# Selection scores of an attention step: high and low query rows stacked in one stationary operand

**Profiler page.** The page is one execution under the profiler, slowest core; times in us unless marked ns, Lnnn a source line. Parts: engine busy times, 40 slices in busy tenths (PEclk is TensorE's granted clock), DMA queues, the critical chain, the costliest instruction groups (busy, mean ns, idle before and its releaser), DMA issues. The chain is left out here.

```text
span 2493.8 us, 40234 instructions
## 1 busy us (share of the span) xinstructions
PE 2285.6 (92%) x15950; PEld 2053.3 (82%) x15950; DVE 1305.5 (52%) x2960; ACT 948.2 (38%) x1911; POOL 514.0 (21%) x877
## 2 busy tenths in 40 slices
PE   6999988999999999859779886999999999999999
PEld 6999977777777778648767664769999999989998
DVE  5123137767667767733477686453333333355555
ACT  4124115545445545422266565112222222144444
POOL 0000004333324332200177574100000000001110
PEclk9999999999999999869699897999999999999999
DMA  4124636645446443197110002321111111122223
GB/s 132 51 69 168 242 110 217 211 156 175 156 153 209 163 145 120 39 272 248 35 60 5 9 7 76 121 74 51 42 50 42 50 42 44 57 76 81 78 69 115
DMA packets 213285, 263.10 MB, mean 106 GB/s; under 512 B 32386, under 2 KB 180098, under 8 KB 203746
## 3 DMA queue, kind: packets, MB, share of 16 engines
q1 hardware_dynamic: 194376, 157.61, 20.8%
q0 software_dynamic: 18752, 103.37, 12.0%
HBM read 202.76 MB, written 65.05 MB: 107 GB/s over the span
## 5 line engine op out<-in xcount | busy, mean ns | idle before, releaser
L1453 PE MATMUL f<-hH,wH 128*128 128x352 f32 x1056 | 341.5, 323 | 5.2 <-DVE wL L1339 5.2
L1453 PE MATMUL f<-hL,wH 128*128 128x352 f32 x1056 | 339.1, 321 | 0.0
L1453 PE MATMUL f<-hH,wL 128*128 128x352 f32 x1056 | 338.8, 321 | 0.0
L2406 ACT CAST a_XTH<-cpt 64x256 fp32r<-64x256 f32 (+1 forms) x576 | 201.5, 350 | 198.1 <-PE cpt L2613 187.5
L2523 DVE TENSOR_TENSOR a_XTL<-cpt,a_XTH 64x256 fp32r<-64x256 f32 (+1 forms) x576 | 230.4, 400 | 27.0 <-ACT a_XTH L2406 18.4
L1468 PE MATMUL f<-wdH,aH 128*128 128x256 f32 (+1 forms) x792 | 225.1, 284 | 5.3 <-DVE aL L1391 4.6
L1468 PE MATMUL f<-wdH,aL 128*128 128x256 f32 (+1 forms) x792 | 224.3, 283 | 0.0
L1468 PE MATMUL f<-wdL,aH 128*128 128x256 f32 (+1 forms) x792 | 224.2, 283 | 0.0
L587 POOL TENSOR_SCALAR a_Pr<-a_Pr,a_cf 128x640 f32<-128x640 f32 (+7 forms) x128 | 204.3, 1614 | 73.2 <-DVE a_cf L731 73.1
L2628 PE MATMUL cph<-a_XTH,a_w1H 128*128 128x512 f32 x512 | 215.3, 421 | 0.0
L2628 PE MATMUL cph<-a_XTL,a_w1H 128*128 128x512 f32 x512 | 204.0, 398 | 0.0
(11 more groups left out here) (459 smaller groups left out, 5402.5 us busy)
## 6 DMA issues: line engine op xcount, KB each, us to landing
v_s<-a_X SPq DMA_DIRECT2D x32, 512.0 KB, 6.6
raw<-in_w_in POOLq DMA_DIRECT2D x12, 1024.0 KB, 5.9
a_V<-v_s SPq DMA_DIRECT2D x6, 2048.0 KB, 14.3
raw<-in_w_gate SPq DMA_DIRECT2D x22, 512.0 KB, 3.8
raw<-in_w_val SPq DMA_DIRECT2D x22, 512.0 KB, 3.8
wraw<-in_w_down SPq DMA_DIRECT2D x44, 256.0 KB, 3.5
z_tok<-stage SPq DMA_DIRECT2D x48, 128.0 KB, 3.6
a_akq<-hq SPq DMA_DIRECT2D x32, 192.0 KB, 5.5
```

Of the source, the lines that this page charges most:

```text
L1453: last = nc.tensor.matmul(bank[3 * a + n][:, 0:w], wp[:, a, k, :], hp[:, k, c0:c0 + w], start=(k + part == 0), stop=(k == KD - 1 and part ...
L2406: nc.scalar.copy(turned(XTH, u, s, k, g, a), split(bank(at, k)[:], u, k, g, a)).then_inc(h_ready, 1)
```

**Timings so far.**

- time, median of 3 runs: 2494.36 us (2493.5 to 2501.58)
- the profiled execution's own time: 2495.57 us
- its span: 2493.8 us
- TensorE busy, share of the span: 92%
- VectorE / ScalarE / GpSimd busy: 52% / 38% / 21%
- mean granted TensorE clock: 0.96
- score matmuls (L2654): 3 x 64, from 390.1 to 1008.0 us
- bank copies of the scores (L2397): 16, median 568 ns
- window 600 to 650 us, busy TensorE / VectorE / ScalarE: 47.28 / 37.04 / 28.56 us
- granted TensorE clock in that window: 1.00

**Computes.**

```python
def slc_attend(q, ks, vs, idx, sel_ok, qpos):
    ...
    def block(xs):
        ...
        s = jnp.einsum('bqgrd,bqgnd->bqgrn', qb, kg) * (NSA_DK ** -0.5)
        p = masked_softmax(s, ok[:, :, :, None, :])
        return jnp.einsum('bqgrn,bqgnd->bqgrd', p, vg)
```

```python
def compress_rows(rows, pe, w1, w2):
    ...
    proj = jnp.einsum('bnsgd,psdh->pbngh', ch, w1)
    bias = jnp.einsum('psd,psdh->ph', pe, w1)
    h = proj[0, :, 0:n_blk] + bias[0]
    for p in range(1, CMP_PARTS):
        h = h + proj[p, :, p:p + n_blk] + bias[p]
    return jnp.einsum('bngh,hd->bngd', jax.nn.silu(h), w2)
```

**Patch.** The stationary operand for the scores gets the high rows of the queries in columns 32 to 63 and the low rows in columns 96 to 127 of one tile that is 160 wide. One 128-wide matmul on the high keys gives high x high in the lower half of the bank and low x high in the upper half; one 64-wide matmul on the low keys adds high x low to the lower half. So two matmuls of 512 columns stand where three stood, and two steps fill the bank. ScalarE copies the upper half (64 partitions) to `sx`, VectorE adds the lower half to it, and the transfer to `s_x` then takes 64 rows, 32 times instead of 16. The waits of `score` and `blocks` on `s_kept` follow.

```diff
@@ -2072,7 +2072,7 @@
         X = [sb(f"X{i}", [P, 2, 4, 512]) for i in range(3)]
         XTH, XTL = (sb(n, [P, 2, 2, NG, 258], F32R) for n in ("XTH", "XTL"))
         KTH, KTL = (sb(n, [P, 2, 512], F32R) for n in ("KTH", "KTL"))
-        qpH, qpL = (sb(n, [P, 2, 7 * 32], F32R) for n in ("qpH", "qpL"))
+        qp = sb("qp", [P, 2, 5 * 32], F32R)
         hs = sb("hs", [P, 2, 2, NG, 256])
         w2 = sb("w2", [P, 2, 2, DK])
         bias = sb("bias", [P, 4])
@@ -2082,7 +2082,7 @@
         pe2, idx = keep["pe2"], keep["idx"]
         qblk = sb("qblk", [P, DB, 32])
         q_raw = sb("q_raw", [P, R, DT])
-        sx = sb("sx", [P, 2, 512])
+        sx = sb("sx", [64, 2, 512])
         kvc = sb("kvc", [P, 2, 512])
         akq = sb("akq", [P, 4, 3, P])
         vin = sb("vin", [P, 4, P])
@@ -2112,7 +2112,7 @@
         w_in, q_in = sem("w_in"), sem("q_in")
         x_in = [consts_sb["soft"][f"p3_x_in{i}"] for i in range(3)]
         row_ready, row_kept, bias_ready, bias_kept, q_ready = (sem(n) for n in ("row_ready", "row_kept", "bias_ready", "bias_kept", "q_ready"))
-        xt_clear = sem("xt_clear")
+        xt_clear, lq_kept = sem("xt_clear"), sem("lq_kept")
         w1H_ready, w1L_ready = sem("w1H_ready"), sem("w1L_ready")
         t_ready = [sem(f"t_ready{i}") for i in range(3)]
         h_ready, l_ready, kt_ready, mm_ready = (sem(n) for n in ("h_ready", "l_ready", "kt_ready", "mm_ready"))
@@ -2288,7 +2288,7 @@
 
             def scores(n):
                 sp.wait_ge(s_kept, n + 1)
-                sp.dma_start(scratch["s_x"][n // 2, 4 * (n % 2):4 * (n % 2) + 4].rearrange("s r x -> (s r) x"), sx[:, n % 2, :]).then_inc(s_out2[n % 2], 16)
+                sp.dma_start(scratch["s_x"][n // 4, 2 * (n % 4):2 * (n % 4) + 2].rearrange("s r x -> (s r) x"), sx[:, n % 2, :]).then_inc(s_out2[n % 2], 16)
 
             def blocks_out(u):
                 sp.wait_ge(c_kept, u + 1)
@@ -2320,10 +2320,8 @@
                     values(j)
                 elif at % 2 == 1 and j < TILES + 4:
                     prompt_rows(j - TILES)
-                if u < DB and s == 4:
-                    scores(2 * u)
-                if u >= 1 and s == 0:
-                    scores(2 * u - 1)
+                if at % 2 == 0 and 2 <= at <= PAIRS:
+                    scores(at // 2 - 1)
                 if u >= 1 and s == 5:
                     blocks_out(u - 1)
                 if at % 2 == 0 and at >= 2:
@@ -2337,7 +2335,7 @@
             out(NN - 1)
             states_out(NN - 1)
             for i in range(2):
-                sp.wait_ge(s_out2[i], 16 * DB)
+                sp.wait_ge(s_out2[i], 16 * (PAIRS // 4))
                 sp.wait_ge(c_out[i], 16 * (DB // 2))
             for i in range(3):
                 sp.wait_ge(v_out[i], 16 * len(range(i, TILES, 3)))
@@ -2390,11 +2388,11 @@
                                                 ACT.Silu, bias=bias[:, 2 * k + m:2 * k + m + 1])
                 last.then_inc(hs_ready, 1)
 
-            def keep_scores(n):
-                act.wait_ge(s_ready, 4 * (n + 1))
+            def keep_low_queries(n):
+                act.wait_ge(s_ready, 2 * n + 2)
                 if n >= 2:
                     act.wait_ge(s_out2[n % 2], 16 * (n // 2))
-                nc.scalar.copy(sx[:, n % 2, :], st[:]).then_inc(s_kept, 1)
+                nc.scalar.copy(sx[:, n % 2, :], st[64:P, :]).then_inc(lq_kept, 1)
 
             def high_parts(at, k):
                 u, s = at // NS, at % NS
@@ -2424,10 +2422,8 @@
             exponentials(0)
             for at in range(LAST):
                 u, s = at // NS, at % NS
-                if u < DB and s == 4:
-                    keep_scores(2 * u)
-                elif u >= 1 and s == 0:
-                    keep_scores(2 * u - 1)
+                if at % 2 == 0 and 2 <= at <= PAIRS:
+                    keep_low_queries(at // 2 - 1)
                 for k in range(2):
                     if at + 1 < LAST:
                         high_parts(at + 1, k)
@@ -2532,9 +2528,13 @@
             def queries(u):
                 if u >= 2:
                     dve.wait_ge(s_ready, NS * (u - 1))
-                nc.vector.tensor_copy(qpH[:, u % 2, 96:128], qblk[:, u, :]).then_inc(qp_ready, 1)
+                nc.vector.tensor_copy(qp[:, u % 2, 32:64], qblk[:, u, :]).then_inc(qp_ready, 1)
                 dve.wait_ge(qp_ready, 2 * u + 1)
-                nc.vector.tensor_tensor(qpL[:, u % 2, 96:128], qblk[:, u, :], qpH[:, u % 2, 96:128].bitcast(F32), ALU.subtract).then_inc(qp_ready, 1)
+                nc.vector.tensor_tensor(qp[:, u % 2, 96:128], qblk[:, u, :], qp[:, u % 2, 32:64].bitcast(F32), ALU.subtract).then_inc(qp_ready, 1)
+
+            def keep_scores(n):
+                dve.wait_ge(lq_kept, n + 1)
+                nc.vector.tensor_tensor(sx[:, n % 2, :], sx[:, n % 2, :], st[0:64, :], ALU.add).then_inc(s_kept, 1)
 
             nc.vector.memset(XTH[:].bitcast(F32), 0.0)
             nc.vector.memset(XTL[:].bitcast(F32), 0.0).then_inc(xt_clear, 1)
@@ -2544,8 +2544,7 @@
             nc.vector.memset(attT[:], 0.0)
             nc.vector.memset(keep["hg_ss"][:], 1.0)
             nc.vector.memset(ones[:], 1.0)
-            nc.vector.memset(qpH[:].bitcast(F32), 0.0)
-            nc.vector.memset(qpL[:].bitcast(F32), 0.0)
+            nc.vector.memset(qp[:].bitcast(F32), 0.0)
             nc.vector.memset(qblk[:], 0.0).then_inc(q_ready, 1)
             dve.wait_ge(q_ready, 1)
             dve.wait_ge(xt_clear, 1)
@@ -2572,6 +2571,8 @@
                 n = at // 2
                 if at + 1 < LAST:
                     low_parts(at + 1, 0)
+                if at % 2 == 0 and 2 <= at <= PAIRS:
+                    keep_scores(at // 2 - 1)
                 if u >= 1 and s == 4:
                     keep_blocks(u - 1)
                 if at + 1 < LAST:
@@ -2643,16 +2644,21 @@
                 pe.wait_ge(kt_ready, at + 1)
                 if at == 0:
                     pe.wait_ge(row_kept, 1)
-                elif s % 4 == 0:
-                    pe.wait_ge(s_kept, at // 4)
+                elif s % 2 == 0:
+                    pe.wait_ge(s_kept, at // 2)
                 if u >= 1 and s == 4:
                     pe.wait_ge(c_kept, u)
                 if s == 0:
                     pe.wait_ge(qp_ready, 2 * u + 2)
-                at0 = 96 - 32 * (s % 4)
-                for part, (q, keys) in enumerate(((qpH, KTH), (qpL, KTH), (qpH, KTL))):
-                    last = nc.tensor.matmul(st[:], q[:, u % 2, at0:at0 + P], keys[:, at % 2, :], start=(s % 4 + part == 0), stop=(s % 4 == 3 and part == 2))
-                last.then_inc(s_ready, 1)
+                at0 = 32 - 32 * (s % 2)
+                both = lambda **flags: nc.tensor.matmul(st[:], qp[:, u % 2, at0:at0 + P], KTH[:, at % 2, :], **flags)
+                rest = lambda: nc.tensor.matmul(st[0:64, :], qp[:, u % 2, at0:at0 + 64], KTL[:, at % 2, :], start=False, stop=False)
+                if s % 2 == 0:
+                    both(start=True, stop=False)
+                    rest().then_inc(s_ready, 1)
+                else:
+                    rest()
+                    both(start=False, stop=True).then_inc(s_ready, 1)
 
             def blocks(u):
                 n = 256 if u < DB else NCP
@@ -2660,7 +2666,7 @@
                 if u == 0:
                     pe.wait_ge(w_in, 16)
                 if u < DB:
-                    pe.wait_ge(s_kept, min(2 * u + 3, 2 * DB))
+                    pe.wait_ge(s_kept, min(4 * u + 6, 4 * DB))
                 else:
                     pe.wait_ge(c_kept, DB)
                 for g in range(NG):
```

**Effect.** Run time went up by 0.52%.

The changed kernel takes 2510.72 us (median of 10 runs, 2505.32 to 2520.03); the kernel before, timed beside it, 2497.58 us (10 runs, 2493.5 to 2504.04). The ratio is 1.0052 (95% interval 1.0036 to 1.0067): 13 us slower. The profiled execution has a span of 2507.4 us, 13.6 us more than before.

A forecast was written before the change was run, and what follows sets the result against it. The prediction took TensorE at full clock to bound the kernel where the change acts; -15 (matmuls) + 14 (waits of the blocks) + 3 (operand width) = +2 us gave 2496 us, range 2486 to 2504.

The forecast's parts named there:

- The sum counted idle time at its own length: Compression stage: TensorE's clock at full rate, the blocks' waits not made up; -15 + 14 + 3 = +2 us.
- TensorE is the bound there, and one matmul less in each of 64 steps is worth 64 x 0.23 = 15 us: Score matmuls in the compression: one of 512 columns, 0.23 us, falls away in each of 64 steps, 15 us less.
- The 64-wide operand costs 3 us: Score matmuls: width switches of 0.1 us, one or two in every odd step, cost 3 to 5 us; 3 taken.
- Seven waits of 2 us at the blocks, 14 us: Fifth step, seven of eight rows: blocks need the same bank and wait 2 us for VectorE's add, 14 us more.
- An even step without blocks hides the add: Ordinary even step: VectorE's add would be out by 622.4, before the scores come at 623.17.

The follow-up runs named there:

- the late release alone: Kernel before, three score matmuls kept; in seven fifth steps VectorE copies the whole bank behind the next step's first low parts, instead of ScalarE early: 2526.46 us, ratio 1.0117.

**Why the prediction was wrong.**

It forecast 2496 us, in a range of 2486 to 2504, no change most likely; measured were 2510.72 us against 2497.58 us. The main cause of the measured slowdown is that the second-layer matmuls of the compression (the blocks), seven times, wait 1.0 to 2.8 us for VectorE's add, 14.4 us in all, and that TensorE's clock halves after three of these waits. Both are shown. In the kernel before, with its three score matmuls, the bank's copy was given to VectorE behind the low parts in just those seven steps: it took 2526.46 us against 2496.56. In the changed kernel, the add was put ahead of the scan's weighing products in those steps: it took 2484.46. And with TensorE kept at work in each of the seven waits by eight matmuls whose results nothing reads, and the add as late as ever, it took 2502.32.

- **The sum counted idle time at its own length: wrong, and this is the step that failed.** The clock had no term in it. The prediction took the clock for full and said that TensorE is never idle there for more than about half a microsecond but for issue. Yet behind 2.2, 2.4 and 2.8 us of idle TensorE its granted clock fell to half for some 7 to 10 us, 11.9 us lost in the trace (an estimate from the granted clock of the windows). With the wait filled by eight matmuls each time, the clock stayed at 1.00 behind all seven and the time was 8.4 us less, though the blocks started about as late. The trace of before had the sign of it, a wait of 1.3 us for the scan's states and half clock behind it:

```profile
913.89 1.85 PE L2748 MATMUL chg<-a_vsel,a_KEtd 32*128 32x512 f32 x2 [1.31 <-DVE a_S L2503]
```

```profile
916.00:920.00 4.00, 4.00 (x13) 0.50 0.00 0
```

- **TensorE is the bound there, and one matmul less in each of 64 steps is worth 64 x 0.23 = 15 us: right in the beat, too high in the sum.** The score matmuls are one start of 0.23 us fewer in each step. But the 32 steps in which the scan's products follow became only 3.0 us shorter together, against 7.6 us for the other 32: some 10.6 us in all. Once the blocks waited for nothing the kernel was 12 us faster than before. Why the products end no sooner behind fewer score matmuls was not found.
- **The 64-wide operand costs 3 us: wrong.** The starts of the score matmuls and of the work behind them are as far apart as before (0.31, 0.24 and 0.33 us). The 0.1 us that had been put down to the width stands there without a change of width too. The term was 3 us too high.
- **Seven waits of 2 us at the blocks, 14 us: right in number and sum.** The trace has 7 waits with 14.4 us in all; that they are uneven, 1.0 to 2.8 us, was not foreseen, and evened out. They arise since VectorE takes its instructions in order: the add has to sit behind the weighing products and low parts of the step. The Trainium skill (TensorE: Matmul & The Clock Gate, "Architectural detail: the array is 16× 32×32, not 1× 128×128") says that ScalarE and VectorE are strictly first in, first out; the trace agrees: the add starts at 499.43, when the low parts begun at 497.67 are through, though ScalarE's half was ready at 496.2.
- **An even step without blocks hides the add: right.** No wait of the score matmuls for the add appears in the list of waits.

The account, by the two traces: -10.6 (matmuls) +14.4 (waits of the blocks) +11.9 (clock behind them) = +15.7 us; measured in the stage +15.4, over the whole kernel +13. The forecast was +2: it had 4.4 us too much saved, 3 us too much for the width, and nothing for the clock.

**What to carry to other kernels.**

When a change moves the release of a shared buffer to another engine, look for the user of it that comes soonest, not for the usual one: 25 of 32 releases were hidden here, and the seven with a second user of the bank decided the time. Put such a release ahead of work that nobody awaits yet. And where TensorE is the bound at full clock, price an idle stretch at its length plus what half clock may cost behind it (here behind waits of 1.3 us and of more than 2); for the blocks that added 11.9 us to 14.4 in one trace, and 18.8 to 14.7 with the late release alone. A matmul taken out is worth its beat only where the work behind it moves up, which in half of the steps here it mostly did not.

**What the runs showed of the hardware.**

- The price of a short idle stretch is not the same in each place: behind waits of 2.1 to 2.8 us the clock fell in three of five places in the changed kernel's trace and in five of six with the late release alone, each time costing 3.4 to 5.1 us. One wait of 2.2 us had a fall behind it and two others of 2.2 us had none. Behind the shorter waits of the blocks, 0.8 to 1.6 us, there was none; behind three waits of 1.3 us for the scan's states in each trace there were one to three. What decides it in one place is not shown.
- A stationary operand of 64 columns beside ones of 128 cost no extra time (starts 0.31 and 0.24 us apart, as 0.31 and 0.23 with 128 columns throughout), and a matmul with it took the same beat for 512 columns.
- ScalarE's copy of 64 partitions x 512 took 584 ns, of 128 partitions 568 ns: halving the partitions saved nothing, and the 32 half copies took twice as long in all as the 16 whole ones.
